# P times V ahead of the next scores, and one attention unit instead of two in the narrowest token range

**Profile.** One profiled execution on the slowest core, in us unless ns is written; L12 is line 12 of the kernel. 1 busy time (PEld: TensorE's weight loads), 2 busy tenths in 40 slices (PEclk: granted clock), 3 DMA queues, 4 the chain that ended last, 5 costly groups with the idle time before them and its releaser, 6 DMA issues.

```text
span 1837.7 us, 29485 instructions; the slowest of 8 cores (1835.2 to 1837.7 us)
## 1 busy us (share of the span) xinstructions
PE 1797.2 (98%) x10384; PEld 943.7 (51%) x10384; DVE 717.9 (39%) x1854; ACT 450.3 (25%) x1124; POOL 164.4 (9%) x191
## 2 busy tenths in 40 slices
PE   5999999999999999999999999999999999999997
PEld 2466654554545545555444444455555556544443
DVE  0000376766766764444212212122222222236666
ACT  0111254555545542111111111111111111004321
POOL 3000000000000000000000000000000000004432
PEclk9999999999999999999999999999999999999999
DMA  9940626302303302322345544447444444476733
GB/s 148 170 72 1 95 40 103 47 8 41 47 1 47 47 2 47 50 35 35 58 70 83 84 75 69 76 75 113 70 69 70 69 69 70 109 155 196 229 126 115
DMA packets 41276, 141.76 MB, mean 77 GB/s; under 512 B 5872, under 2 KB 9456, under 8 KB 38128
## 3 DMA queue, kind: packets, MB, share of 16 engines
q0 software_dynamic: 27440, 97.36, 33.9%
q1 hardware_dynamic: 13696, 42.51, 8.0%
HBM read 218.72 MB, written 22.42 MB: 131 GB/s over the span
## 4 chain that ended last, share of the span: by engine, by line
PE 90%; DVE 3%; issue 3%; ACT 2%; DMA 1%; DVEq 0%; POOL 0%; ACTq 0%; POOLq 0%
PE ps L453 26%; PE ps L442 20%; PE ps L348 14%; PE ps L461 13%; PE ps L481 13%; PE ps L358 2%; ACT SCR L512 2%; DMA RING<-w 1%; DVE SCR L655 1%; PE ps L402 1%; PE ps L415 1%; PE ps L320 1%; PE ps L375 1%; DVE SCR L700 0%; DVE SCR L640 0%
## 5 line engine op out<-in xcount | busy, mean ns | idle before, releaser
L442 PE MATMUL ps<-XT,RING 128*128 128x512 bf16 (+2 forms) x2560 | 494.2, 347 | 0.0
L453 PE MATMUL ps<-XT,RING 128*128 128x512 bf16 (+2 forms) x2560 | 483.7, 347 | 0.0
L453 PEld LDWEIGHTS ps<-XT,RING 128*128 128x128 bf16 x2560 | 250.5, 98 | 220.1
L442 PEld LDWEIGHTS ps<-XT,RING 128*128 128x128 bf16 x2560 | 241.8, 98 | 208.9 <-issue 11.9
L720 DVE SCALAR_TENSOR_TENSOR SCR<-SCR,ps 128x512 f32<-128x512 f32 (+2 forms) x80 | 48.6, 608 | 481.4 <-PE ps L461 481.4
L781 POOL DMA_DIRECT2D RING<-w x140 | 74.6, 540 | 1267.5 <-PE ps L442 544.5
L512 ACT ACTIVATE SCR<-SCR,nm 128x257 f32<-128x257 f32 (+1 forms) x272 | 134.1, 495 | 169.1 <-DVE nm L640 158.8
L348 PE MATMUL ps<-XT,RING 128*128 128x512 bf16 (+2 forms) x768 | 147.2, 354 | 20.0 <-DMA RING<-w 14.0
L570 ACT ACTIVATE SCR<-ps 128x512 f32<-128x512 f32 (+2 forms) x80 | 42.7, 534 | 426.1 <-PE ps L453 426.1
L461 PE MATMUL ps<-YC,RING 128*128 128x512 bf16 (+2 forms) x640 | 130.7, 347 | 0.0
L461 PE MATMUL ps<-QA,RING 128*128 128x512 bf16 (+2 forms) x640 | 130.7, 347 | 0.0
(11 more groups left out here) (125 smaller groups left out, 1371.8 us busy)
## 6 DMA issues: line engine op xcount, KB each, us to landing
RING<-w POOLq DMA_DIRECT2D x140, 512.0 KB, 7.0
y<-RING SPq DMA_DIRECT2D x16, 1024.0 KB, 4.6
XT<-x SPq DMA_DIRECT2D x18, 512.0 KB, 6.9
XT<-xt POOLq DMA_DIRECT2D x8, 512.0 KB, 24.1
YC<-w POOLq DMA_DIRECT2D x8, 512.0 KB, 43.1
YC<-x SPq DMA_DIRECT2D x16, 256.0 KB, 6.9
QA<-x SPq DMA_DIRECT2D x16, 256.0 KB, 7.0
XT<-wo POOLq DMA_DIRECT2D x2, 2048.0 KB, 28.7
```

The costliest lines, as they stand in the source:

```text
L442: ins = e.matmul(bank(b)[:, 0:w], lhsT=slot(i)[:, kc, :], rhs=xcut(n)[:, kc, :], start=kc == 0, stop=kc == 15)
L453: ins = e.matmul(bank(b)[:, 0:w], lhsT=slot(i)[:, kc, :], rhs=xcut(n)[:, kc, :], start=kc == 0, stop=kc == 15)
```

**Old kernel.**

| | before |
|---|---|
| median of the times | 1839.15 us (1838.52 to 1839.39) |
| profiled execution, its own time | 1839.2 us |
| span of its slowest core (core 3) | 1837.7 us |
| TensorE busy | 1797.2 us, 98% of the span |
| VectorE busy | 717.9 us, 39% |
| ScalarE busy | 450.3 us, 25% |
| granted TensorE clock, each core | 0.998 |
| convolution blocks (line 442), first to last start | 201.7 to 766.6 us |
| TensorE in the chain of waits | 90% |

**Reference program.**

```python
proj = jnp.einsum('bld,de->ble', x, w_in)
gb, gc, h, z_c, q, k, v, z_a, gate_c, gate_a = jnp.split(proj, SPLIT_OFFSETS, axis=-1)
conv_out, conv_state = short_conv(gc * h, conv_prev, conv_w)
y_c = jax.nn.silu(z_c) * gb * conv_out
o, k_state, v_state = attend_fn(q, k, v)      # window 128, softmax with a sink, ALiBi
y_a = jax.nn.silu(z_a) * o
merged = (jax.nn.sigmoid(gate_c) * jnp.einsum('blc,cd->bld', y_c, w_conv_out)
          + jax.nn.sigmoid(gate_a) * jnp.einsum('bla,ad->bld', y_a, w_attn_out))
out = jnp.einsum('bld,de->ble', merged, w_out)
y = layer_norm(ALPHA * x + out, ln_g, ln_b)
```

**Patch.** The counter g now counts units, not gaps. Units have their gaps behind the parts 0 and 2 of a range (scores, normalising, P times V) and behind the parts 1 and 3 (transposes), but in the range n = 4, of 256 tokens, only behind part 0 and part 3. In a gap, P times V of unit g - 3 stands ahead of the scores of unit g. The number of units and the work of each are as before; they now reach to the eighth channel chunk.

```diff
@@ work_order()
                 if part == 3:
                     w += [("ce", c, n)]
-                k = g // 2
-                if g % 2 == 0:
-                    w += [("n", unit(k - 1))] if unit(k - 1) else []
-                    w += [("s", unit(k))] if unit(k) else []
-                    w += [("pv", unit(k - 3))] if unit(k - 3) else []
-                else:
-                    w += [("pt", unit(k - 1))] if unit(k - 1) else []
-                g += 1
-    assert (g // 2) - 3 >= nu
+
+                if part in (0, 2) and (n < 4 or part == 0):
+                    w += [("n", unit(g - 1))] if unit(g - 1) else []
+                    w += [("pv", unit(g - 3))] if unit(g - 3) else []
+                    w += [("s", unit(g))] if unit(g) else []
+                    g += 1
+                if part in (1, 3) and (n < 4 or part == 3):
+                    w += [("pt", unit(g - 2))] if unit(g - 2) else []
+    assert g - 3 >= nu
```

**After the run.** Run time went down by 0.57%.

| | before | after |
|---|---|---|
| median, 5 executions each | 1838.84 us | 1828.55 us |
| ratio to before | | 0.9943, 95% interval 0.9927 to 0.9959 |
| span of the slowest core in the profiled execution | 1837.7 us | 1827.2 us |
| granted TensorE clock, each core | 0.998 | 0.998 |
| TensorE busy | 1797.2 us | 1796.1 us |

The kernel is 0.57% faster, 10.3 us.

The account below looks back on a forecast made before the run. The prediction took TensorE to bound the stage: 9.8 us from six chunks plus about 1 us from the seventh make 10.8 us, and 1839.15 - 10.8 = 1828.4 us, range 1823.5 to 1833.

Parts of the forecast that it names:

- TensorE bounds the stage: Convolution stage, 205 to 715 us: TensorE waits for other engines only 13 times, 9.6 us; only waits and switch costs can change.
- 1.64 us lost in each of six ranges: 256-token range, six full channel chunks: 0.88 us before transposes plus 0.76 us before P times V, 9.8 us in all.
- about 1 us in the seventh: 256-token range of the seventh channel chunk: one transpose wait of 1.03 us, about 1 us to save.
- Both waits: 256-token range: transposes wait 0.88 us on VectorE's normalised P, P times V 0.76 us on ScalarE's copy; both should go.
- The order gives nothing by itself: Gaps between projection blocks: putting P times V ahead of the scores was claimed to save no time by itself.
- each switch between kinds of matmul costs 0.11 to 0.14 us: TensorE's changes of matmul shape: about 0.11 to 0.14 us each, with unseen P times V to scores assumed the same.
- the way by which the kernel would have ended at 1844.6 us: Rival at 65 gaps: P times V to scores costs 0.25 us more, 16 us in all; slower by over 0.2%: 0.04.
- The saving reaches the end: Stages behind the convolution: TensorE leads them too, so the 10.8 us saving should reach the kernel's end.

**Why the prediction was right.**

The main cause of the outcome: in the 256-token range, two attention units within four short blocks made TensorE wait 13 times for VectorE or ScalarE, and with one unit, and the transposes three blocks behind the gap, it does not wait at all. The seven waits of the transposes come in the main from their distance of one block; the six of P times V from a 0.36 us copy on ScalarE that stood behind exponentials, and either one unit or the new order takes them away. The convolution stage went from 564.8 to 554.0 us, and the kernel from 1838.84 to 1828.55. The new distribution of the units alone, with the old order, gave 1828.46 us.

- *TensorE bounds the stage, and only its waits can go.* Right. It was busy 1797.2 us before and 1796.1 after; its 13 waits in this stage, 9.6 us, went to none.
- *1.64 us lost in each of six ranges and about 1 us in the seventh, 10.8 us in all.* The sum is right, its terms are less even, so that it is partly luck that they add up. By start times, against the 1.76 us from block to transposes where nobody waits, the transposes lose 0.44 us in the first chunk, 0.88 in four, 1.23 in the fifth and 1.19 in the seventh, not 0.88 in six and 1.0 in the last. That makes 0.44 + 4 x 0.88 + 1.23 + 1.19 = 6.4 us, and with 0.76 us six times for P times V 10.9 us; the stage became 10.8 us shorter.
- *Both waits go with one unit in this range and three blocks between its scores and the next ones.* Right, but it takes the place of the transposes too. With one unit and the transposes one block after the gap, seven waits stayed, 4.2 us in all by start times, and the kernel took 1833.6 us. The prediction gave the number of units and the distance in one breath, and counted a distance that isn't the one that matters: from these scores to the next ones it is four blocks, and the three blocks lie between the gap and the transposes. Of the transposes' wait, this last distance is the main reason. That one unit is needed besides is not shown; two units with later transposes were not run.
- *The order gives nothing by itself, as each switch between kinds of matmul costs 0.11 to 0.14 us whichever it is.* Right for the price of the gap, and right within the change. The price of one switch is less sure: a block of 512 columns takes 3.55 us to the scores and 3.46 to the transposes, which is 0.09 us between them, and the other switches can't be told apart from the matmuls beside them. The switch from P times V to scores, unseen before, makes a gap no dearer: from one block to the next across it, it is 4.21 us in either order, so the way by which the kernel would have ended at 1844.6 us is closed. The Trainium skill, in "TensorEngine Tiling (Array Packing)", section "Tiling Modes", says that a change of the tiling mode drains TensorE. Either order has the same number of such changes, three a gap, and the 4.21 us in both agree with that. Taken as a statement on the old distribution, though, the step would be wrong. There the order alone saved 6.1 us: 4.3 us of P times V's waits went, as its copy no longer stands behind the exponentials, and the transposes' waits shrank from 5.3 to 3.5 us, as the convolution's tanh moved ahead too. The two parts of the change remove the same waits, so their gains against the kernel before (11.0 us for the distribution, 6.1 us for the order) don't add: with both the kernel takes 1828.55 us, with the distribution alone 1828.46.
- *The saving reaches the end.* Right. The stage is 10.8 us shorter, as forecast, the span 10.5 and the kernel 10.3. TensorE entered the stage 0.7 us later, and this was lost in the first 33 us, ahead of everything that the change touches.

**What to carry to other kernels.**

Where the leading engine is 98% busy, list its waits: 13 waits, 9.6 us as the profile counts them and 10.9 by start times, were the whole of what this change could gain, and they all sat in the narrowest range, where the blocks that hide the other engines' work are shortest. Count the distance between dependent steps in time and not in blocks, and see whose backlog from the wider range before stands ahead of the step.

Where an engine takes its work in the order of a list, put a short copy that frees a buffer ahead of long work that must wait for its input: here the 0.36 us copy behind such work cost TensorE 0.76 us in each of six ranges. Two changes that remove the same wait must not be added up; run each alone.
